# Two more places for expert weights that are used once, with the first two experts' rows picked together

## The diff under test

Two places are added, for the seventh and eighth of the first eight pieces: `spare`, over the merged gates once the mixer's products have read them, and a place in two halves, one in the last part of `wnat`, one in the last third of `spare`. Each is filled once, and the ring of six goes on behind them. The second expert's rows are picked while the first expert's gate and up products run, into another bank and another tile (`xst1`, in the room of `orow`), by a one-hot of their own (`oneh1`); the second expert's gate and up products follow at once, in banks 5 and 6, ahead of the first expert's down products. The first `combine` opens the sums, and the biases are added between blocks 15 and 16, for which the loop is cut in two. Three small tiles move into the room of others.

```diff
         def moe_slot(m):
-            at = m % SLOTS
-            two = (whm[:, 0:2, :], wmh[:, 0:2, :], wmh[:, 2:4, :], wmx[:, :, :], wnat[:, 0:2, :], wnat[:, 2:4, :])[at]
-            return two.rearrange("p a n -> p (a n)")
+            at = m if m < SLOTS + 2 else (m - 2) % SLOTS
+            return (whm[:, 0:2, :], wmh[:, 0:2, :], wmh[:, 2:4, :], wmx[:, :, :], wnat[:, 0:2, :], wnat[:, 2:4, :],
+                    spare[:, 0:2, :], None)[at]
+
+        def moe_half(m, a_):
+            if m == SLOTS + 1:
+                return (wnat[:, 4, :], spare[:, 2, :])[a_]
+            return moe_slot(m)[:, a_, :]
...
-                elif m > 5:
-                    sp.wait_ge(S("chunk_used"), m - SLOTS + 1)
+                elif m == 6:
+                    sp.wait_ge(S("mix_psum"), 3)
+                elif m > 7:
+                    sp.wait_ge(S("chunk_used"), m - 7)
...
-            def block_chunks(b, e, e_before):
+            def block_chunks(b, e, e_before, lead=0):
                 for c in range(PAIR):
-                    sp.wait_ge(S("chunk_used"), PAIR * b + c - 7)
+                    sp.wait_ge(S("chunk_used"), PAIR * b + c - 7 - (lead if c < GU_CH else 0))
                     if c < GU_CH:
-                        gate_up(c + 4, e, c)
+                        gate_up(c + 10, e, c)
                     else:
-                        down(c + 4, e_before, c - GU_CH)
-            with sp.Fori(2, NE) as b:
+                        down(c + 10, e_before, c - GU_CH)
+            block_chunks(2, 2, 1, 2)
+            with sp.Fori(3, NE) as b:
                 block_chunks(b, b, b - 1)
...
             rows_in(0)
+            first_one_hot(1, oneh1)
...
             gated(0)
-            one_hot(1)
+            rows_in(1, xst1, 2)
             hidden(0)
             hidden_in(0)
-            rows_in(1)
-            with dve.Fori(1, nblk) as b:
+            block(1, oneh1, 5)
+            with dve.Fori(2, nblk) as b:
+                block(b, oneh, 0)
...
-            gate_up(0, 0, 0)
-            experts_bias()
+            gate_up(0, 0, 0, range(2))
+            gather(1, oneh1, 2)
+            gate_up(0, 0, 0, range(2, GU_CH))
+            pe.wait_ge(S("xst_ready"), 2)
+            gate_rows(0)
+            gate_up(1, 4, 0, range(GU_CH), xst1, 5)
+            down(0, 8, 0)
+            pe.wait_ge(S("hidden_out"), 2)
+            gather(2)
+            pe.wait_ge(*reached("gmT_ready"))
+            combine(0, False, True)
+            gate_rows(1)
             pe.wait_ge(*reached("table_ready"))
             nblk = pe.value_load(tab[0:1, MAX_BLK + 3:MAX_BLK + 4], min_val=NE, max_val=MAX_BLK)
-            pe.wait_ge(S("hidden_out"), 1)
-            gather(1)
-            gate_rows(0)
-            with pe.Fori(1, nblk) as b:
-                gate_up(b, 4, b - 1)
-                down(b - 1, 8, b - 1)
-                pe.wait_ge(S("hidden_out"), b + 1)
-                gather(b + 1)
-                combine(b - 1, False)
-                gate_rows(b)
-            down(nblk - 1, 4, nblk - 1, final=True)
+
+            def blocks(lo, hi):
+                with pe.Fori(lo, hi) as b:
+                    gate_up(b, 10, b - 2)
+                    down(b - 1, 14, b - 2)
+                    pe.wait_ge(S("hidden_out"), b + 1)
+                    gather(b + 1)
+                    combine(b - 1, False)
+                    gate_rows(b)
+
+            blocks(2, NE // 2)
+            experts_bias()
+            blocks(NE // 2, nblk)
+            down(nblk - 1, 10, nblk - 2, final=True)
             combine(nblk - 1, True)
```

More of the change, by code:

```diff
@@ L245, in build @@
         bdn = sb(moe, "bdn", [NE, D])
-        sb(moe, "moe_gap", [P, QK - 6144])
+        yjunk = sb(moe, "yjunk", [TS, D])
+        sb(moe, "moe_gap", [P, QK - 6144 - D])
         x1 = sb(moe, "x1", [P, 3, D])
@@ L273, in build @@
         sl = sb(moe, "sl", [P, 3])
-        sl0 = sb(moe, "sl0", [P, 3])
+        sl0 = sb(moe, "sl0", [P, 3, 2])
         blkbase = sb(moe, "blkbase", [P, 1])
@@ L287, in build @@
         hst = sb(moe, "hst", [P, KT, 2, QW])
-        hturn = sb(moe, "hturn", [P, 2 * 2 * KT * QW])
-        hb = sb(moe, "hb", [P, 2 * 2 * KT * QW])
         sg = sb(moe, "sg", [P, 2, KT * QW])
@@ L292, in build @@
         orow = sb(moe, "orow", [P, 512])
-        ysamp = sb(moe, "ysamp", [TS, D])
-        yjunk = sb(moe, "yjunk", [TS, D])
         sums = sb(moe, "sums", [TS, 8])
+        oneh1 = sb(moe, "oneh1", [P, 3, BLK])
+        spare = sb(moe, "spare", [P, 3, CH])
         x1T = [xres[:, t, 0:KT * r].rearrange("p (k i) -> p k i", k=KT) for t, r in ((0, P), (1, P), (2, TS))]
@@ L298, in build @@
         moe.close()
+        hturn = place(0, "hturn", [P, 2 * 2 * KT * QW])
+        hb = place(D, "hb", [P, 2 * 2 * KT * QW])
+        ysamp = place(2 * D, "ysamp", [TS, D])
+        xst1 = orow.rearrange("p (h k r) -> p h k r", h=2, r=QW)
         sb(keep, "arena", [P, ARENA])
@@ L347, in moe_slot @@
         def moe_slot(m):
-            at = m % SLOTS
-            two = (whm[:, 0:2, :], wmh[:, 0:2, :], wmh[:, 2:4, :], wmx[:, :, :], wnat[:, 0:2, :], wnat[:, 2:4, :])[at]
-            return two.rearrange("p a n -> p (a n)")
+            at = m if m < SLOTS + 2 else (m - 2) % SLOTS
[5 more added lines that the diff above has]
+            return moe_slot(m)[:, a_, :]
         def moe_sem(m):
-            return S(f"moe_in{m % SLOTS}")
+            return S(f"moe_in{m if m < SLOTS + 2 else (m - 2) % SLOTS}")
         def moe_landed(eng, m, rep=0):
-            eng.wait_ge(moe_sem(m), 16 * (m // SLOTS + 1) + 16 * rep)
+            times = (1 if m < SLOTS + 1 else 2) if m < SLOTS + 2 else (m - 2) // SLOTS + 1
+            eng.wait_ge(moe_sem(m), 16 * times + 16 * rep)
         def gate_up_done(eng, b):
@@ L494, in gate_up @@
             def gate_up(m, e, j):
-                sp.dma_start(moe_slot(m), wgu[bass.ds(e, 1), j * 256:(j + 1) * 256, :].rearrange(
-                    "e (p a) n -> p (e a n)", a=2)).then_inc(moe_sem(m), 16)
+                rows_ = wgu[bass.ds(e, 1), j * 256:(j + 1) * 256, :]
+                if m == SLOTS + 1:
+                    for a_ in range(2):
+                        sp.dma_start(moe_half(m, a_), rows_.rearrange("e (p a) n -> p (e a) n", a=2)[:, a_, :]).then_inc(
+                            moe_sem(m), 16)
+                else:
+                    sp.dma_start(moe_slot(m).rearrange("p a n -> p (a n)"), rows_.rearrange(
+                        "e (p a) n -> p (e a n)", a=2)).then_inc(moe_sem(m), 16)
             def down(m, e, j):
-                sp.dma_start(moe_slot(m), wdn[bass.ds(e, 1), j * 512:(j + 1) * 512, :].rearrange(
+                sp.dma_start(moe_slot(m).rearrange("p a n -> p (a n)"), wdn[bass.ds(e, 1), j * 512:(j + 1) * 512, :].rearrange(
                     "e (p a) n -> p (e a n)", a=4)).then_inc(moe_sem(m), 16)
@@ L545, in _ @@
             sp.wait_ge(S("chunk_used"), PAIR * extra + PAIR * NE - 7)
-            down(4, last, 0)
+            down(10, last, 0)
             sp.wait_ge(S("chunk_used"), PAIR * extra + PAIR * NE - 6)
-            quarter = moe_slot(5).rearrange("p (a n) -> p a n", a=4)
+            quarter = moe_slot(11).rearrange("p a (c n) -> p (a c) n", c=2)
             for i in range(2):
@@ L1569, in _, with first_one_hot @@
             dve.wait_ge(S("mask_made"), 3)
[L1570 to L1573, removed]
+            own.then(v.scalar_tensor_tensor(out=sl0[:, :, :], in0=rank[:, :, 0:2], scalar=1.0, in1=mask[:, :, 0:2],
+                                            op0=ALU.add, op1=ALU.mult))
+            def first_one_hot(n, at):
+                v.tensor_tensor(at[:, :, :], bc(iota64[:, :].unsqueeze(1), [P, 3, BLK]), bc(sl0[:, :, n:n + 1], [P, 3, BLK]),
+                                ALU.is_equal).then_inc(S("oneh_ready"), 1)
+            first_one_hot(0, oneh)
             own.then(v.tensor_tensor(above[:, :, :], bc(total.unsqueeze(1), [P, TOPK, NE]), limits[:, :, :], ALU.is_gt))
@@ L1594, in _, with rows_in @@
             v.tensor_reduce(gm[:, :, :], pick2[:, :, :, :].rearrange("p t j e -> p t e j"), X, ALU.add).then_inc(stage("gm_ready"), 1)
-            def rows_in(n):
+            def rows_in(n, to=xst, at=0):
                 dve.wait_ge(S("gath_done"), n + 1)
-                v.transpose(xst[:, :, :, :].rearrange("p h k r -> p (h k r)"), bank[0]).then_inc(S("xst_ready"), 1)
+                v.transpose(to.rearrange("p h k r -> p (h k r)"), bank[at]).then_inc(S("xst_ready"), 1)
             rows_in(0)
+            first_one_hot(1, oneh1)
             own.then(v.tensor_tensor(ovc[:, :, :], ovc[:, :, :], bc(incl[0:1, :].unsqueeze(1), [1, MAX_OV, NE]),
@@ L1620, in one_hot, with gated, hidden @@
                                 bc(sl[:, :].unsqueeze(2), [P, 3, BLK]), ALU.is_equal).then_inc(S("oneh_ready"), 1)
-            def gated(b):
+            def gated(b, at=oneh):
                 dve.wait_ge(S("oneh_ready"), b + 1)
                 dve.wait_ge(S("gcol_ready"), b + 1)
```

(49 more changed lines are left out.)

## The program it belongs to

```python
def run_block(args):
    tok_b, g_b, e = args
    h = xpad[tok_b] @ w_gate_up[e] + b_gate_up[e]
    gate, up = h[:, :D_FF], h[:, D_FF:]
    gate = jnp.minimum(gate, SWIGLU_LIMIT)
    up = jnp.clip(up, -SWIGLU_LIMIT, SWIGLU_LIMIT)
    hmid = (up + 1.0) * (gate * jax.nn.sigmoid(SWIGLU_ALPHA * gate))
    out = hmid @ w_down[e] + b_down[e]
    return out * g_b[:, None].astype(out.dtype)

outs = lax.map(run_block, (buf_tok.reshape(n_blk, MOE_BLOCK), buf_g.reshape(n_blk, MOE_BLOCK), blk_exp))
y = jax.ops.segment_sum(outs.reshape(n_slot, D_MODEL), buf_tok, num_segments=n_tok + 1)[:n_tok]
```

## Where the time went without the edit

| | before |
|---|---|
| time, median of 3 runs | 1463.5 us (1461.99 to 1463.66) |
| the profiled execution's own time | 1461.35 us |
| its span | 1459.6 us |
| TensorE matmul busy | 1340.1 us (92%) |
| VectorE busy | 569.3 us (39%) |
| ScalarE busy | 285.5 us (20%) |
| share of the last chain: DMA, TensorE | 46%, 45% |
| moved by DMA | 539.50 MB, mean 370 GB/s |

### One profiled run, no edit

The page is one execution under the profiler, slowest core; times in us unless marked ns, Lnnn a source line. Parts: engine busy times, 40 slices in busy tenths (PEclk is TensorE's granted clock), DMA queues, the critical chain, the costliest instruction groups (busy, mean ns, idle before and its releaser), DMA issues.

```text
span 1459.6 us, 24515 instructions
## 1 busy us (share of the span) xinstructions
PE 1340.1 (92%) x10126; PEld 666.5 (46%) x10126; DVE 569.3 (39%) x895; ACT 285.5 (20%) x596; POOL 98.1 (7%) x206
## 2 busy tenths in 40 slices
PE   6997999988999799999999999999999999999994
PEld 5996888875775433333332333333333333233331
DVE  2985898777534622222212221222122212221224
ACT  4765544444120100000000000000000000000002
POOL 1000000110300000000000000000000000000002
PEclk9999999997899899999999999999999999999997
DMA  7896899869679689999999999999999999999992
GB/s 223 277 395 221 285 325 313 276 226 342 238 306 380 257 363 428 430 427 428 429 427 429 427 428 429 428 428 428 428 429 428 428 428 428 428 428 428 428 426 84
DMA packets 105678, 539.50 MB, mean 370 GB/s; under 512 B 11020, under 2 KB 74108, under 8 KB 78036
## 3 DMA queue, kind: packets, MB, share of 16 engines
q1 hardware_dynamic: 94864, 523.82, 88.8%
q10 hardware_dynamic: 9508, 10.76, 2.5%
q0 software_dynamic: 1264, 4.35, 0.9%
HBM read 522.53 MB, written 60.56 MB: 399 GB/s over the span
## 4 chain that ended last, share of the span: by engine, by line
DMA 46%; PE 45%; DVE 5%; ACT 2%; issue 1%; POOL 0%; SPq 0%; DVEq 0%; ACTq 0%; POOLq 0%
DMA wmx<-in_w_down_dram 45%; PE psum L2173 9%; PE psum L2154 6%; PE psum L1917 4%; PE psum L1718 3%; PE psum L1719 3%; PE psum L1720 3%; PE psum L1712 3%; PE psum L2078 2%; PE psum L2140 2%; PE psum L2192 1%; DMA x_tok<-in_x_sample_dram 1%; PE psum L1811 1%; PE psum L1815 1%; PE psum L2034 0%
## 5 line engine op out<-in xcount | busy, mean ns | idle before, releaser
L2154 PE MATMUL psum<-wnat,xst 128*32 128x512 f32 x1984 | 219.3, 594 | 0.5 <-DVE xst L1599 0.5
L1633 DVE STREAM_TRANSPOSE hturn<-psum 128x1024 f32<-128x1024 f32 x32 | 40.0, 1250 | 404.6 <-PE psum L2154 404.6
L1718 PE MATMUL psum<-xh,wh 128*128 128x264 f32 x464 | 139.9, 302 | 6.5 <-DVE wlow L1091 6.0
L2173 PE MATMUL psum<-wmx,hst 128*64 128x512 f32 x496 | 113.0, 597 | 30.2 <-DMA wmx<-in_w_down_dram 30.2
L1720 PE MATMUL psum<-xh,wlow 128*128 128x264 f32 x464 | 133.4, 288 | 0.0
L1719 PE MATMUL psum<-xl,wh 128*128 128x264 f32 x464 | 133.3, 287 | 0.0
L2173 PE MATMUL psum<-wmh,hst 128*64 128x512 f32 x496 | 113.3, 597 | 19.9 <-DMA wmh<-in_w_down_dram 19.9
L2154 PEld LDWEIGHTS psum<-wnat,xst 128*32 128x32 f32 x1984 | 61.4, 110 | 135.5 <-issue 135.5
L1029 ACT ACTIVATE sg<-hb 128x512 f32<-128x512 f32 x32 | 20.2, 631 | 526.6 <-DVE hb L1642 526.6
L2154 PE MATMUL psum<-wmh,xst 128*32 128x512 f32 x1056 | 119.2, 592 | 0.0
L2154 PE MATMUL psum<-whm,xst 128*32 128x512 f32 x1024 | 115.7, 592 | 0.4 <-DVE xst L1599 0.4
(11 more groups left out here) (411 smaller groups left out, 1519.1 us busy)
## 6 DMA issues: line engine op xcount, KB each, us to landing
wnat<-in_w_gate_up_dram SPq DMA_DIRECT2D x62, 2048.0 KB, 20.6
wmh<-in_w_gate_up_dram SPq DMA_DIRECT2D x33, 2048.0 KB, 24.9
whm<-in_w_gate_up_dram SPq DMA_DIRECT2D x32, 2048.0 KB, 23.5
wmh<-in_w_down_dram SPq DMA_DIRECT2D x31, 2048.0 KB, 25.4
wmx<-in_w_down_dram SPq DMA_DIRECT2D x31, 2048.0 KB, 25.5
wraw<-in_w_in_dram SPq DMA_DIRECT2D x37, 1024.0 KB, 8.8
out_dram<-in_cache_kv_w_dram SPq DMA_DIRECT2D x32, 1023.5 KB, 8.1
hs<-in_state_ssm_dram SPq DMA_DIRECT2D x8, 1024.0 KB, 10.3
```

Of the source, the lines that this page charges most:

```text
L1633: v.transpose(hturn[:, :].rearrange("p (f c i) -> p f c i", c=4, i=QW), psum[:, 0:2, :].rearrange("p h (f i c) -> p (h f) c i", c=4, i=QW) ...
L1718: mm(out, hi[:, k, :], xh[:, k, :], start=(k == 0), stop=False)
L2154: last = mm(bank[h][q * QW:(q + 1) * QW, :], xst[:, h, k, :], w[:, a_, q, :, :, :], start=(k == 0), stop=(k == KT - 1))
L2173: last = mm(bank[2][BLK * half:BLK * half + BLK, :], hst[:, k, :, :].rearrange("p h r -> p (h r)"), w[:, col:col + 512], start=(k == 0), s ...
```

## Timing with the edit

New time over old: 0.9932, so faster.

The changed kernel takes 1453.82 us (median of 4 runs, 1452.48 to 1454.32) against 1463.58 us before (4 runs): a ratio of 0.9932 with an interval of 0.9915 to 0.995, so it is faster by 9.8 us. The forecast was 1455 us.

What follows compares the result with a forecast made beforehand. The prediction took expert weights arriving at 428 GB/s as the bound, so only dry time before 540 us counted: 17.1 us becomes 3.2 + 1.9 + 3.5 = 8.6, 8.5 us less, giving 1455 us (1452 to 1460).

Steps and rivals of the forecast that it cites:

- Bound by transfers, so only what moves a transfer counts: From 540 us on weights arrive at 428 GB/s without a gap; reordering TensorE counts only if it moves a transfer.
- free in the loop: The biases leave 5.6 us of TensorE's early path for the loop, where TensorE waits for weights anyway: nothing.
- The first gap: Between 488 and 512 us, 13.0 us dry; two added pieces fill 9.8 us and 3.2 us stay.
- A gap of 1.9 us ahead of the seventh piece that waits for a used place: Six pieces in hand last 29.4 us; the seventh's place comes 31.3 us after the first: 1.9 us dry.
- The second gap: Two pieces after the 1.9 us gap: place free at 44.6 us, queue empty at 41.1: 3.5 us dry.
- The sum: Dry time before 540 us falls from 17.1 to 8.6 us, so 8.5 us less: 1455 us.
- The way to a slower kernel that was named: Two pieces buy nothing, later gaps (5.4 against 4.1 us) stand alone, biases' 5.6 us unhidden: about 1470 us; slower 0.05.

## Looking back

### Why the prediction was right, with one gap in another place

**The main cause.** The kernel's end is set by how long the queue of weight transfers stood dry around the start of the expert stage, and the change cuts that time from two sides: two more pieces of 2 MB are asked for early, and a new order of products frees the places for the later ones sooner. Dry means here the time that the moved bytes fall short of 428 GB/s, the rate of the steady stage. It was 17.9 us before and is 9.1 us now; the 8.7 us between account for the 8.8 us by which the profiled span is shorter. In the seven kernels that were traced beside the one before, dry time and end move together to within 0.8 us.

It takes both sides. With the two places alone (biases and order of products as before) the kernel took 1460.7 us, with the new order alone (six pieces in hand, that is, asked for before TensorE has used one) 1460.8 us. Both are 2.0 us less than before by the traces, and by the medians so little that the intervals of their ratios reach 1.0; both sides together took 1453.8 us. With six pieces in hand the queue was dry for 13.0 us (old order) and 13.4 us (new order) before TensorE freed a place, which no order of the products behind can fill. With eight, the end follows TensorE's path to the seventeenth piece, the first one of the fourth expert: where it was asked for 2.76, 6.13 and 6.28 us later than in the changed kernel (early pick undone; the whole order undone; only the biases put back early), the last wait for weights ended 3.1, 6.8 and 6.8 us later.

**Bound by transfers, so only what moves a transfer counts.** Right. The 12 products that add the experts' biases are the test: in the middle of the loop over experts, leaving them out altogether changed the end of the last wait for weights by 0.1 us, while put ahead of the loop they moved it by 6.8 us. The forecast had called them free in the loop, and they are.

**The first gap, 13.0 us dry ahead of the first use of a piece (488 to 512 us), filled by two pieces of 4.9 us each, 3.2 us left.** Right: the changed kernel moves 370 GB/s there, and 24 x (1 - 370/428) = 3.3 us. The rate of 428 GB/s is the term under all of this. The HBM Reference of the Trainium skill (section Specifications (TRN2)) says that a core which streams alone gets well above its share of 358 GB/s, at about 425; the trace agrees, with 428 over hundreds of microseconds.

**A gap of 1.9 us ahead of the seventh piece that waits for a used place, and 3.5 us two pieces later.** The sum held, the place of the first did not: 0.5 us stood there (540 to 552 us), while 1.3 us more than before opened between 512 and 530 us. The forecast took six pieces as being in hand without a pause; the pick of the second expert's rows, now between the first expert's second and third piece, lets the third place free 2.7 us later, and the queue ran low at about 523 us. What was dry there was no longer missing at the seventh piece, as TensorE's path sets when that one is asked for (31.0 us after the first such piece; 31.3 forecast).

The second gap was 3.4 us for 3.5, and that it came so near is in part luck. The forecast let the queue run empty 3.5 us ahead of the next request and priced a start from an empty queue at nothing. The queue ran empty later, at about 553 us, some 2 us ahead of the request at 555.11 us, and the rest of the gap is the start: 16, 295 and 213 GB/s in the three microseconds from 555 to 558 us. Together 5.2 us, for 5.4 forecast.

**The sum: 8.5 us less, 1455 us.** The profiled spans differ by 8.8 us, the medians by 9.8 us, and the forecast lies 1.2 us over the measured 1453.8 us. It left out 0.8 us that the queue was dry between 512 and 530 us before.

**What the steps did not say.** The forecast booked 9.8 us to the places and a small loss to the rest, as if the places carried the gain. Alone they gave 2.0 us. Of the 6.8 us that the new order adds to them, taking the biases off the early path is 3.7 us, and picking the second expert's rows early, with PSUM banks of its own, 3.1 us. And the places are not worth the same: on top of the new order the first gave 5.1 us, the second 1.6 us. With both, the seventeenth piece is asked for into an empty queue, as early as TensorE's path lets it; with one, the queue still had work when it was asked for. The way to a slower kernel that was named (nothing from the places, biases not hidden, 1470 us) did not come about; with the biases left early, 6.8 us of the gain would have gone, more than the 5.6 us at which the forecast priced them.

Left open: the counts of dry time and the ends agree no better than to 0.8 us. With the new order and six pieces in hand, the queue was dry for 2.8 to 2.9 us less than before and the end came only 2.0 us sooner.

### What to carry to other kernels

Where transfers bound a stage, count the time in which their queue is dry before it runs steadily, and for each gap ask two things: is there a free place, and when does the compute engine free the next one. Room for early pieces and a shorter path to the first freed places were worth 2.0 us each alone here and 8.8 us together, and whichever is now the later one tells what the next place or the next moved product is worth. Work that only has to be done once, like the biases here, belongs where the engine waits for data anyway, not on the path that frees the first places.

### What the runs showed that was not expected

- After the 12 bias products (stationary operands of 32 rows: 8 with 128 columns, 4 with 8; 4.6 us in all in the changed kernel), in which TensorE was busy all the time, its granted clock fell from 1.00 to 0.50 (2.4 to 1.2 GHz) and came back within the next expert's products, which took 15.57 us there in place of 13.87. It happened both ahead of the loop and in its middle. In the kernel before, the clock stayed at 1.00 over the same biases; there two products of 128 rows stand between them, and the pick of rows follows in place of an expert's products. Which of the two keeps it up, no run separates.
- A piece asked for while others were under way cost nothing extra; one asked for into an empty queue did. With one place filled early the seventeenth piece was asked for at 556.29 us behind others, and the rate stayed at 426 GB/s (552 to 570 us). In the changed kernel the piece asked for at 510.71 us found the queue all but empty (41 GB/s just before it):

```profile
510.00:512.00 2.00, 2.00 (x24) 0.65 (x20) 0.56 (x1) 1.28 (x1) 0.00 (x0) 1.00 0.55 119
512.00:514.00 2.00, 2.00 (x24) 0.62 (x20) 0.00 (x0) 0.00 (x0) 0.00 (x0) 1.00 0.70 238
514.00:516.00 2.00, 2.00 (x44) 1.05 (x40) 0.00 (x0) 0.00 (x0) 0.00 (x0) 1.00 0.98 418
```

  The last number is GB/s; this is about 1.7 us less than at 428 from the request on. The Trainium skill's page DMA: Bandwidth & Descriptors (section Rules for kernel authors) advises to issue a transfer early and wait for it late, so that its fixed cost overlaps with compute; the rows agree in that a start cost showed only where no other transfer covered it.
- The stretch ahead of the expert stage, nearly the same program in every kernel, ended between 507.0 and 511.6 us in the profiled executions. A comparison of single spans at the level of 2 us has to start behind it.
